# Two-layer diffusion trunk on one core: how the 64x64 triangular inverses of the DeltaNet mixer are grown and copied

**Trace summary.** The page is one execution under the profiler, slowest core; times in us unless marked ns, Lnnn a source line. Parts: engine busy times, 40 slices in busy tenths (PEclk is TensorE's granted clock), DMA queues, the critical chain, the costliest instruction groups (busy, mean ns, idle before and its releaser), DMA issues.

```text
span 1844.0 us, 32378 instructions
## 1 busy us (share of the span) xinstructions
PE 1781.2 (97%) x14069; PEld 1494.2 (81%) x14069; DVE 1006.7 (55%) x1307; ACT 788.0 (43%) x1100; POOL 265.7 (14%) x228
## 2 busy tenths in 40 slices
PE   5999999999999999999999999999999999999997
PEld 4989788888878999888999788887978555556885
DVE  2866435454745443326965345544838543446887
ACT  3355722223435222125355622235346534335775
POOL 2610033132000000003500133240002000000001
PEclk9999999999999999999999999999999999999999
DMA  9661152124644334338451142216567988979994
GB/s 359 210 229 52 47 218 70 49 92 153 213 171 137 104 124 136 137 120 289 173 180 54 64 156 83 81 48 228 191 224 277 358 306 316 351 269 390 386 377 196
DMA packets 175190, 351.31 MB, mean 191 GB/s; under 512 B 5161, under 2 KB 60481, under 8 KB 174544
## 3 DMA queue, kind: packets, MB, share of 16 engines
q1 hardware_dynamic: 170880, 334.49, 51.0%
q0 software_dynamic: 4176, 14.86, 2.2%
HBM read 320.48 MB, written 28.84 MB: 189 GB/s over the span
## 4 chain that ended last, share of the span: by engine, by line
PE 79%; DMA 7%; DVE 5%; ACT 5%; issue 2%; POOL 1%; SPq 0%; POOLq 0%; DVEq 0%; ACTq 0%
PE bank L1790 7%; PE bank L1197 6%; PE bank L1199 5%; PE bank L1198 5%; PE bank L1652 3%; PE bank L1766 3%; PE bank L1650 3%; PE bank L1651 3%; PE bank L1237 3%; PE bank L1769 3%; PE bank L1767 3%; PE bank L1239 3%; PE bank L1238 3%; PE bank L1460 2%; PE bank L1598 2%
## 5 line engine op out<-in xcount | busy, mean ns | idle before, releaser
L1949 ACT ACTIVATE ring_split<-ring 128x1024 fp32r<-128x1024 f32 (+2 forms) x84 | 119.5, 1440 | 175.4 <-DMA ring<-in_ffn_w_up 100.0
L1199 PE MATMUL bank<-hT_hi,ring_split 128*128 128x384 f32 x576 | 193.8, 336 | 0.0
L2865 DVE TENSOR_TENSOR ring_split<-ring,ring_split 128x2048 fp32r<-128x2048 f32 (+1 forms) x28 | 73.8, 2670 | 140.8 <-ACT ring_split L1949 140.8
L1197 PE MATMUL bank<-hT_hi,ring_split 128*128 128x384 f32 x384 | 139.9, 364 | 0.9 <-ACT oT L1949 0.5
L1239 PE MATMUL bank<-ring_split,hT_hi 128*128 128x256 f32 x480 | 136.0, 283 | 0.0
L794 DVE TENSOR_TENSOR ring_split<-ring,w_upper_a 128x2048 fp32r<-128x2048 f32 (+2 forms) x54 | 96.5, 1814 | 59.3 <-PE bank L1790 40.1
L1198 PE MATMUL bank<-hT_lo,ring_split 128*128 128x384 f32 x384 | 128.3, 334 | 0.0
L1652 PE MATMUL bank<-hT_hi,ring_split 128*128 128x384 f32 x352 | 118.8, 337 | 0.0
L1650 PE MATMUL bank<-hT_hi,ring_split 128*128 128x384 f32 x352 | 117.6, 334 | 0.0
L1651 PE MATMUL bank<-hT_lo,ring_split 128*128 128x384 f32 x352 | 117.2, 333 | 0.0
L1237 PE MATMUL bank<-w_gran,hT_hi 128*128 128x256 f32 x384 | 108.3, 282 | 1.3 <-ACT ktok L1949 1.3
(11 more groups left out here) (463 smaller groups left out, 4405.5 us busy)
## 6 DMA issues: line engine op xcount, KB each, us to landing
ring<-in_w_in SPq DMA_DIRECT2D x28, 2048.0 KB, 9.2
ring<-in_ada_w SPq DMA_DIRECT2D x24, 2048.0 KB, 12.6
ring<-in_moe_w_down SPq DMA_DIRECT2D x18, 1536.0 KB, 8.8
ring<-in_moe_w_gate SPq DMA_DIRECT2D x26, 1024.0 KB, 7.8
ring<-in_moe_w_up SPq DMA_DIRECT2D x26, 1024.0 KB, 10.0
ring<-in_w_branch SPq DMA_DIRECT2D x8, 1536.0 KB, 13.2
ring<-in_ffn_w_gate SPq DMA_DIRECT2D x11, 1024.0 KB, 5.4
ring<-in_ffn_w_up SPq DMA_DIRECT2D x11, 1024.0 KB, 7.9
```

The lines of the kernel that those rows point to most:

```text
L1197: mm(out, hi, hT_hi[:, k], start=k == 0, stop=False)
L1199: last = mm(out, lo, hT_hi[:, k], start=False, stop=k == KT - 1)
L1949: return go(out, in_, ACT.Copy)
```

**Old kernel.**

| | us |
|---|---|
| median of three runs | 1846.33 |
| profiled execution, first to last instruction (span) | 1844.0 |
| PE busy | 1781.2 |
| DVE busy | 1006.7 |
| ACT busy | 788.0 |
| POOL busy | 265.7 |

**Reference program.**

```python
m = jnp.where(strict, jnp.einsum('nbhid,nbhjd->nbhij', kb, kc) * decay, 0.0)
t_inv = lax.linalg.triangular_solve(eye + m, eye, left_side=True, lower=True, unit_diagonal=True)
u = jnp.einsum('nbhij,nbhje->nbhie', t_inv, vc * bc[..., None])
w = jnp.einsum('nbhij,nbhjd->nbhid', t_inv, kb * jnp.exp(gc)[..., None])
```

**Patch.** The level is rewritten so that the identity is added to V and the growth products give the new U and T whole. DVE adds the identity to the first product while moving it out of PSUM, `D_VT` then holds identity plus product, and the two later products are the new U and the new T, which are only copied.

- DVE now does the two eviction adds of V (before: two copies of ACT), then copies one half of U and one half of T (before: two adds for each).
- ACT now copies the other half of U and of T, behind `gates_of(pair, "w..")`.
- The start of T is no longer masked and added on DVE: the start of U is turned with the identity on PE (`turn_u`, 16 products behind the first product of level 1), and ACT and DVE copy a half each. The mask `lm_rows` is gone.
- The growth of T (`grown_t`) no longer alternates between two quadrants. One of the two lanes changes its partition half between reading and writing, in each level the other way round, so that 16 products go round all four quadrants. The PSUM bank is now fixed by the lane, not by the half read, in `grown_t` at every level and in `grown_u` at levels 2 and 4.

```diff
-                def lanes(bank, lhsT, rhs):
+                QUADS = ((0, 0), (1, 1), (0, 1), (1, 0))
+
+                def turn_m():
...
-                def crossed(bank, lhsT, rhs):
+                def turn_u():
                     for h in range(DNH):
-                        for rows_in, rows_out in ((0, 0), (1, 1), (0, 1), (1, 0)):
...
+                        for c, d in QUADS:
+                            last = mm(lane_bank(3, c)[CH[d], h], D_U[d][CH[c], h], eyeP[CH[c]], start=True, stop=True)
                     return last
+                def by_mask(odd):
+                    for h in range(DNH):
+                        for c, d in QUADS:
+                            last = mm(lane_bank(2, c)[CH[d ^ (c & odd)], h], D_C[d][CH[c], h], D_U[d][CH[c], h], start=True, stop=True)
+                    return last
+                def grown_u(odd):
+                    for h in range(DNH):
+                        for c, d in QUADS:
+                            r = CH[d ^ (c & odd)]
+                            last = mm(lane_bank(4, d)[CH[c], h], D_T[c][r, h], D_VT[c][r, h], start=True, stop=True)
+                    return last
+                def grown_t(odd):
+                    for h in range(DNH):
+                        for c in range(2):
+                            for d in range(2):
+                                r = CH[d ^ (c & odd)]
+                                last = mm(lane_bank(3, c)[CH[d ^ (c & 1 - odd)], h], D_VT[c][r, h], D_T[c][r, h], start=True, stop=True)
+                    return last
@@ PE, a level @@
+                        odd = (s - 1) % 2
-                        crossed(2, D_C, D_U).then_inc(S["d_w"], 1)
+                        by_mask(odd).then_inc(S["d_w"], 1)
+                        if s == 1:
+                            turn_u().then_inc(S["d_tt"], 1)
                         fill(pair, f"w{s}")
...
-                        crossed(4, D_T, D_VT).then_inc(S["d_uu"], 1)
+                        grown_u(odd).then_inc(S["d_uu"], 1)
                         if s < LAST:
-                            lanes(3, D_VT, D_T).then_inc(S["d_tt"], 1)
+                            grown_t(odd).then_inc(S["d_tt"], 1)
                         fill(pair, f"u{s}")
@@ ACT @@
+                    wait(act, "d_tt", layer, LAST * pair + 1)
+                    copy(D_T[0], lane_bank(3, 0)).then_inc(S["d_t"], 1)
                     for s in range(1, LAST + 1):
-                        wait(act, "d_w", layer, 5 * pair + s)
-                        for x in range(2):
-                            copy(D_VT[x], lane_bank(2, x)).then_inc(S["d_we"], 1)
                         gates_of(pair, f"w{s}")
+                        wait(act, "d_uu", layer, LAST * pair + s)
+                        copy(D_U[0], lane_bank(4, 0)).then_inc(S["d_u"], 1)
+                        if s < LAST:
+                            wait(act, "d_tt", layer, LAST * pair + s + 1)
+                            copy(D_T[0], lane_bank(3, 0)).then_inc(S["d_t"], 1)
                         gates_of(pair, f"u{s}")
@@ DVE @@
-                    for c in range(2):
-                        last = v.tensor_tensor(D_T[c], lane_bank(3, c), rows_mask, ALU.mult)
-                    link(last)
-                    for c in range(2):
-                        last = v.tensor_tensor(D_T[c], D_T[c], eye, ALU.add)
-                    last.then_inc(S["d_t1"], 1)
                     lower_gates(splits_by(pair, "turn"))
                     for s in range(1, LAST + 1):
+                        wait(dve, "d_w", layer, LAST * pair + s)
+                        for c in range(2):
+                            v.tensor_tensor(D_VT[c], lane_bank(2, c), eye, ALU.add).then_inc(S["d_we"], 1)
+                        if s == 1:
+                            wait(dve, "d_tt", layer, LAST * pair + 1)
+                            v.tensor_copy(D_T[1], lane_bank(3, 1)).then_inc(S["d_t"], 1)
                         wait(dve, "d_uu", layer, LAST * pair + s)
+                        v.tensor_copy(D_U[1], lane_bank(4, 1)).then_inc(S["d_u"], 1)
                         if s < LAST:
+                            wait(dve, "d_tt", layer, LAST * pair + s + 1)
+                            v.tensor_copy(D_T[1], lane_bank(3, 1)).then_inc(S["d_t"], 1)
                         lower_gates(splits_by(pair, f"u{s}"))
```

More of the change, by code:

```diff
@@ L125 @@
            b_mm=3, b_v=3, b_t=3, b_ev=3,
-           d_x=9, d_d0=6, d_e=12, d_pool=6, d_m=6, d_mt=3, d_t1=6, d_ct=30, d_w=15, d_we=30,
-           d_tt=12, d_uu=15, d_tu=27, d_uvk=6, d_uwe=6, d_kd=6,
+           d_x=9, d_d0=6, d_e=12, d_pool=6, d_m=6, d_mt=3, d_t1=3, d_ct=30, d_w=15, d_we=30,
+           d_tt=15, d_uu=15, d_u=30, d_t=30, d_uvk=6, d_uwe=6, d_kd=6,
            s_ws=12, s_vn=6, s_z=6, s_st=6, s_o=6, s_or=6,
@@ L157, in constants @@
     parts.append((np.arange(P)[:, None] % ADA_M == np.arange(ADA_W)[None, :]))
-    ci, cj, half0 = np.arange(P)[:, None] % CHUNK, np.arange(CHUNK)[None, :], np.arange(P)[:, None] < CHUNK
+    ci, cj = np.arange(P)[:, None] % CHUNK, np.arange(CHUNK)[None, :]
     parts.append(ci == cj)
@@ L162, in constants @@
         parts.append(np.where(keep, 0.0, MASKED))
-    by_rows = []
     for s in LEVELS:
@@ L167, in constants @@
         parts += [-1.0 * low, -1.0 * up]
-        by_rows.append(-1.0 * np.where(half0, low, up))
-    parts.append(by_rows[0])
     e = np.arange(NE)
@@ L176 @@
 NRES = 5 * P + 128 + 2 + 3 + NE + ADA_W + 3 * CHUNK
-NMASK = (2 * len(LEVELS) + 1) * CHUNK
+NMASK = 2 * len(LEVELS) * CHUNK
 SMALL = 835 + KT * (ADA_W - 2)
@@ L1445, in fill @@
                     assert nfill[0] // 8 == filled(pair, spot)
-                def lanes(bank, lhsT, rhs):
+                QUADS = ((0, 0), (1, 1), (0, 1), (1, 0))
+                def turn_m():
                     for first in range(2):
                         for h in range(DNH):
-                            for x in range(2):
-                                r = CH[x ^ first]
-                                last = mm(lane_bank(bank, x)[r, h], lhsT[x][r, h], rhs[x][r, h], start=True, stop=True)
+                            for d in range(2):
+                                r = CH[d ^ first]
+                                last = mm(lane_bank(4, d)[r, h], D_M[d][r, h], eyeP[r], start=True, stop=True)
@@ L1454, in lanes @@
                     return last
-                def crossed(bank, lhsT, rhs):
+                def turn_u():
                     for h in range(DNH):
-                        for rows_in, rows_out in ((0, 0), (1, 1), (0, 1), (1, 0)):
-                            last = mm(lane_bank(bank, rows_in)[CH[rows_out], h], lhsT[rows_out][CH[rows_in], h],
-                                      rhs[rows_out][CH[rows_in], h], start=True, stop=True)
-                    return last
-                eye2 = [eyeP.unsqueeze(1).to_broadcast([P, DNH, CHUNK])] * 2
+                        for c, d in QUADS:
+                            last = mm(lane_bank(3, c)[CH[d], h], D_U[d][CH[c], h], eyeP[CH[c]], start=True, stop=True)
+                    return last
@@ L1495, in _ @@
                     wait(pe, "d_m", layer, 2 * pair + 2)
-                    lanes(4, D_M, eye2)
-                    crossed(3, eye2, D_M).then_inc(S["d_mt"], 1)
+                    turn_m().then_inc(S["d_mt"], 1)
                     fill(pair, "turn")
@@ L1502, in _ @@
                         wait(pe, "d_ct", layer, 2 * n)
+                        odd = (s - 1) % 2
                         if s == 1:
-                            wait(pe, "d_t1", layer, 2 * pair + 1)
+                            wait(pe, "d_t1", layer, pair + 1)
                         else:
-                            wait(pe, "d_tu", layer, 9 * pair + 2 * s - 3)
-                        crossed(2, D_C, D_U).then_inc(S["d_w"], 1)
+                            wait(pe, "d_u", layer, 2 * LAST * pair + 2 * (s - 1))
+                        by_mask(odd).then_inc(S["d_w"], 1)
+                        if s == 1:
+                            turn_u().then_inc(S["d_tt"], 1)
                         fill(pair, f"w{s}")
[L1509 to L1513, removed]
-                        crossed(4, D_T, D_VT).then_inc(S["d_uu"], 1)
+                        wait(pe, "d_we", layer, 2 * LAST * pair + 2 * s)
+                        wait(pe, "d_t", layer, 2 * LAST * pair + 2 * s)
+                        grown_u(odd).then_inc(S["d_uu"], 1)
                         if s < LAST:
-                            lanes(3, D_VT, D_T).then_inc(S["d_tt"], 1)
+                            grown_t(odd).then_inc(S["d_tt"], 1)
                         fill(pair, f"u{s}")
-                    wait(pe, "d_tu", layer, 9 * pair + 9)
+                    wait(pe, "d_u", layer, 2 * LAST * (pair + 1))
                     for x in range(2):
@@ L2734, in _ @@
                     wait(dve, "d_m", layer, 2 * pair + 2)
-                    eye, rows_mask = (x.unsqueeze(1).to_broadcast([P, DNH, CHUNK]) for x in (eyeP, lm_rows))
```

(14 more changed lines are left out.)

1 line of the change is left out of this document (removed).

**Effect.** The edit hardly moved the run time (+0.46%).

The changed kernel took 1858.8 us in the median (1855.6 to 1861.1, 4 runs), the kernel before 1847.8 (4 runs beside it). The ratio is 1.0046, 95% interval 1.0030 to 1.0061: some 8.5 us slower. The forecast was 1850.0, no change that can be told from none; the time lies in the range of 1844 to 1868, and the change just inside the 9 us that were called no change. It lies outside the forecast's own range of 1846 to 1856. The direction forecast (a little slower) came, but 8.5 us against 3.7 is more than twice the size. (Another 1.5 us of the miss in the time is the kernel before, which took 1847.8 beside it and not 1846.3.)

What follows compares the result with a forecast made beforehand. PE was taken to bound the kernel. Per pair -1.84+0.68+1.78 = +0.62 us, six pairs +3.7, span 1844.0 to 1847.7, plus 2.3 for the median: 1850.0 us; own range 1846 to 1856, full range 1844 to 1868.

Steps and rivals of the forecast that it cites:

- PE sets the end of the stage: Both DeltaNet stages: PE is nearly seamless and sets the end, so the pairs' shift of +3.7 us carries over whole.
- `grown_t` in four quadrants keeps the pace of `crossed`: Growth of T, levels 1 to 4: 0.56 us per 32 loads instead of 1.02, saving 11.0 us, 1.84 a pair.
- rival 1: `grown_t`, `grown_u`: products of different halves into one bank don't overlap; +20.3 us, 1866.6 us; chance 0.18.
- The stall of V behind the subtraction: Levels 3 and 4: V queues behind DVE's subtraction, so PE stands 0.68 and 1.78 us more a pair.
- rival 2: Levels 3 and 4: the stalls don't arise and the saving stands alone; -11.0, 1835.3 us; chance 0.10.
- The other moves at nothing: Split copies of U and T, the turn and POOL's masking beside DVE's V: no time gained or lost.
- rival 3: More places wait (POOL against DVE, slacks of 0.2 to 0.4 used up): +5.6 more, 1855.6 or beyond; past bound 0.06.
- The pair's sum: One pair: -1.84 saved by the growth of T, +0.68 and +1.78 of standing in levels 3 and 4, +0.62 us.

Runs made afterwards that it cites:

- before_quads: Kernel before with the 16 products of T's growth over four quadrants instead of two, operands wrongly paired so only its time counts: 1839.2 us, ratio 0.9948.
- defer_both: Changed kernel with DVE's subtractions behind levels 2 and 3 issued after the adds of V in levels 3 and 4: 1836.0 us, ratio 0.9931 to the kernel before.
- after_again: Changed kernel once more, unaltered, timed beside other runs on one chip: 1857.2 us, ratio 1.0040 to the kernel before.
- warm7: Changed kernel with 7 unused products of the identity in PE's idle time of level 4: 1848.4 us, ratio 0.9995 to the kernel before.
- warm_l4: Changed kernel with 15 unused products of the identity in level 4, which ran over the end of the wait: 1856.8 us, ratio 1.0041 to the kernel before.

**Why the prediction was right or wrong, point by point.**

- **PE sets the end of the stage:** right. before_quads takes some 1.8 us a pair out of PE's list and nothing else, and gets 9.6 us in all. PE's idle time in the two stages of the changed kernel is 14.5 us above that of the kernel before (some 15 expected).
- **`grown_t` in four quadrants keeps the pace of `crossed`:** right, 0.56 us for 32 loads, so rival 1 is out. `grown_u` of levels 2 and 4 kept its pace too. The rule of the Trainium skill ("TensorEngine Tiling (Array Packing)", "Gotcha 1: PSUM Pressure"), that different row tiles can't access one PSUM bank at once, doesn't hold here as it is worded: in `grown_t` products reading different halves write the same bank one after the other, at 13.7 ns a record, into different partitions. Two halves read into one bank and the same partitions, the case that this kernel keeps apart, wasn't tried.
- **The stall of V behind the subtraction:** right in place and mechanism; 2.53 us of waiting a pair (15.2/6), where the prediction, with the 0.27 already there, had 2.73. Level 4 is right to the hundredth (3.92); level 3 is 0.08 shorter, since the subtraction starts 0.53 and not 0.60 us behind the first product. The order rival 2 wanted is what defer_both writes; only by that edit does the saving come through.
- **The other moves at nothing:** right. A DVE copy of 128x256 took 0.42 us (0.41 taken); DVE's adds of V 0.75 for two with POOL at work; level 5 and level 1 start on time, so rival 3 had no part.
- **The pair's sum:** +0.58 us against +0.62 where the clock stayed up.
- **What failed: the step from a wait to time was taken as one to one.** The prediction priced the standing of PE at its length and wrote nothing for what comes after it. It noted that the granted clock was 1.00 in both stages, but not that PE had never stood for 2 us there: its longest stand in front of one of these groups was 0.84 us, before the turn, and 0.21 before a growth. The wait of level 4 cost another 1.5 to 1.6 us in three of six pairs in the profile, two of six in the second. With that the sum of the pairs is +8.1 us in the first profile and +6.6 in the second, and the ratios say +7 to +8.5. The forecast of +3.7 was low by about that term.
- **The range held by luck.** The measured time is past the forecast's own 1856. It lies inside 1868 only because the range was stretched to take in rival 1, and rival 1's mechanism didn't occur. The working of rival 1 has a slip too: the sum passes 9 us from about a third of the loss of pace on ((9-3.7)/(20.3-3.7) = 0.32), not from half.

One check on the size of the missing term: a fall lowered the clock's mean in one 5 us window to 0.66, so (1-0.66) x 5 = 1.7 us of clock, and cost some 1.55 us. The runs of after_again lost 4.3 us more clock than the kernel before, which at that rate is 3.9 us. With the 6 x 0.58 = 3.5 us of the pairs that makes 7.4; the means of the runs differ by 7.3.

**What stays open.** Outside the pairs the profiles differ by a few us for which no edit stands. One piece is known: in front of the sixth pair's turn PE stands for 1.20 us in all changed kernels and 0.84 before. The others are not: from the last pair to the end the kernel before takes 612.8 us, the changed one 616.8 and 617.4, warm7 611.7, warm_l4 612.0, and defer_both 614.5. Behind the first stage falls of the clock stand at different places outside the pairs, besides one at the end (before: at 869 and 1695 us; changed: at 873, 996, 1286, 1706 and 1832). The two kernels with products of the identity are a puzzle: warm7 ended 1.4 us below the kernel before by the means, though its pairs are 3.5 us longer in sum, and what the clock took accounts for only 1.4 of these 4.9; warm_l4 ended 4.0 us below what its pairs say. Both have some 3.6 us less outside the pairs at the same clock, which is beyond the scatter, and no run shows why. So of the 8.7 us by the means between warm7 and the changed kernel, 5.8 are clock, and 3.0 are this. Nor is it shown why the clock falls behind one wait of 2 us and not behind the next.

**What to carry to other kernels.**

When work moves from one engine to another, look at what stands in front of it in the new engine's list at that moment, not at the engine's busy share (DVE was busy 55% and still late by 2 us); the same work put ahead of the unhurried item made 0.4% slower into 0.7% faster. Time saved on a seamless engine counted fully here, but a stall of 2 us on TensorE can cost nearly double, because its clock may fall behind it (six of 24 waits, 1.5 to 1.6 us each): price a new wait with that, or take the wait away before anything else. Measure one repeating unit (here a pair, 32.17 us to 0.02) and not the whole: it showed 0.6 us where twelve runs of the whole program lay 9 to 13 us apart.

**What the runs showed of the hardware that was not expected.**

- A stand of PE of 2.0 us was followed by a stretch at 1.2 GHz in some cases (3, 2, 1 and 0 of six in four profiles), costing 1.5 to 1.6 us each; filling 1.7 us of it with unused products left no fall in six pairs, and inside the pairs stands of 0.2 to 1.2 us were followed by none.
- DVE's subtraction of 128x1024 out of two SBUF operands took 1.62 us instead of 1.22 when it started while POOL was in an operation (level 4; 1.28 to 1.64 at other such places), and 1.22 to 1.23 when it started first; adds with one operand in PSUM kept 0.75 for two in either case.
